# Two expert outputs read back and added inside the last expert item, and the last down chunk multiplied by output half

## What was changed

The read-back of `ybuf` moves from SyncE's queue, behind the first chunk after the items, to ScalarE's queue at step 8 of the last item's 42 steps. The additions of these rows (`add_experts`), which VectorE made after the last item, are made at its steps 14 and 22, and `last_slots` at step 10. In every item, the last chunk is multiplied first for output half 0, then for half 1; a new semaphore lets ScalarE copy half 0 as soon as its own matmuls are done.

```diff
-                if k == 0:
-
-                    sp.wait_ge(scattered, n_items * 16)
-                    for t in range(TT):
-                        rows2 = ybuf[t * 2 * P:(t + 1) * 2 * P, :]
-                        sp.dma_start(back[t], rows2.rearrange("(p k) n -> p k n", k=2)).then_inc(yb_in[t], 16)
...
             def y_out(i):
-                act.wait_ge(consumed, i * EXP_LOADS + (NSTATIC + EXP_LOADS))
                 act.wait_ge(scattered, i * 16 + 16)
                 for q in range(2):
+                    if q == 0:
+                        act.wait_ge(first_half, i + 1)
+                    else:
+                        act.wait_ge(consumed, i * EXP_LOADS + (NSTATIC + EXP_LOADS))
                     nc.scalar.activation(ysb[0:CAP, q * NC:(q + 1) * NC], bank(5 + q)[0:CAP, :], ACT.Copy).then_inc(y_ready, 1)
...
-            item(last_item, EXP_LOADS + 1)
+            def read_back(n):
+                if n == BACK_AT:
+                    act.wait_ge(scattered, last_item * 16 + 16)
+                    for t in range(TT):
+                        rows2 = ybuf[t * 2 * P:(t + 1) * 2 * P, :]
+                        act.dma_start(back[t], rows2.rearrange("(p k) n -> p k n", k=2)).then_inc(yb_in[t], 16)
+
+            item(last_item, EXP_LOADS + 1, read_back)
...
-            item(last_item, EXP_LOADS + 1)
-            last_slots()
-            add_experts(0)
-            add_experts(1)
+            def other_rows(n):
+                if n == SLOTS_AT:
+                    last_slots()
+                if n in ADD_AT:
+                    add_experts(ADD_AT.index(n))
+
+            item(last_item, EXP_LOADS + 1, other_rows)
             add_last(0)
             add_last(1)
...
-                        for c, q in [(c, q) for c in range(2) for q in range(2)]:
+                        for c, q in sorted(((c, q) for c in range(2) for q in range(2)), key=lambda v: v[1] if end else 0):
...
+                            if end and q == 0 and c == 1:
+                                last.then_inc(first_half, 1)
...
+BACK_AT = 8
+ADD_AT = [14, 22]
+SLOTS_AT = 10
```

More of the change, by code:

```diff
@@ L318, in trunk @@
         slot_ready, last_y = sem("slot_ready"), sem("last_y")
+        first_half = sem("first_half")
         consumed = sem("consumed")
@@ L885, in _, with item @@
             last_item = act.value_load(item_expert[0:1, ITEMS + 1:ITEMS + 2], min_val=NE - 1, max_val=ITEMS - 1)
-            def item(i, ahead):
+            def item(i, ahead, between=None):
                 for n, (kind, r, hf) in enumerate(EXP_ORDER):
@@ L903, in item @@
                         hi(n + LEAD, i)
+                    if between is not None:
+                        between(n)
                 y_out(i)
```

## What the kernel has to compute

```python
def moe_swiglu(u, w_router, w_gate, w_up, w_down):
    t = u.reshape(b * s, d)
    logits = jnp.dot(t, w_router, preferred_element_type=jnp.float32)
    top_logit, top_idx = lax.top_k(logits, TOP_K)          # TOP_K = 2, 8 experts
    top_w = jax.nn.softmax(top_logit, axis=-1)
    gate = jnp.einsum('tk,tke->te', top_w, jax.nn.one_hot(top_idx, N_EXPERTS, dtype=jnp.float32))
    out = jnp.zeros_like(t)
    for e in range(N_EXPERTS):
        out = out + gate[:, e:e + 1] * swiglu(t, w_gate[e], w_up[e], w_down[e])   # 1024 -> 3584 -> 1024
    return out.reshape(b, s, d)
...
h = h + moe_swiglu(rmsnorm(h, ffn_norm_gain[1]), ...)
h = h + (p[1] @ w_ple[1]) * jax.nn.sigmoid(rmsnorm(h, ple_norm_gain[1]) @ w_ple_gate[1])
return rmsnorm(h, final_norm_gain)
```

## The kernel as it stood

| | |
|---|---|
| time, median of 3 runs | 1524.87 us (1524.72 to 1527.93) |
| profiled execution | 1525.26 us, its span 1523.5 us |
| TensorE (PE) busy | 1503.0 us, 99% |
| VectorE (DVE) busy | 1224.3 us, 80% |
| ScalarE (ACT) busy | 988.7 us, 65% |
| TensorE's granted clock | 0.999 of full speed |
| chain that ended last | 95% PE, 3% DVE, 1% DMA, 1% ACT |

### Profiler output for the unedited kernel

One profiled execution on the slowest core, in us unless ns is written; L12 is line 12 of the kernel. 1 busy time (PEld: TensorE's weight loads), 2 busy tenths in 40 slices (PEclk: granted clock), 3 DMA queues, 4 the chain that ended last, 5 costly groups with the idle time before them and its releaser, 6 DMA issues.

```text
span 1523.5 us, 21228 instructions
## 1 busy us (share of the span) xinstructions
PE 1503.0 (99%) x7956; PEld 1266.0 (83%) x7956; DVE 1224.3 (80%) x1114; ACT 988.7 (65%) x855; POOL 73.5 (5%) x76
## 2 busy tenths in 40 slices
PE   7999999999999999999999999999999999999998
PEld 6988888888998887888888888888888888888876
DVE  5776545547686799888888889889988989889897
ACT  6544434435725576687786787687677786777666
POOL 5000000000000000000000000000000000010000
PEclk9999999999999999999999999999999999999999
DMA  9432765546533599999999999999999999999990
GB/s 303 143 112 83 255 200 190 192 154 205 167 111 123 175 336 348 374 381 377 381 379 380 378 379 381 375 378 387 368 381 385 372 380 389 368 383 387 372 389 30
DMA packets 206307, 451.41 MB, mean 296 GB/s; under 512 B 12488, under 2 KB 31504, under 8 KB 206000
## 3 DMA queue, kind: packets, MB, share of 16 engines
q1 hardware_dynamic: 200368, 439.22, 80.2%
q0 software_dynamic: 2400, 8.52, 1.6%
q10 hardware_dynamic: 3488, 2.99, 0.7%
HBM read 443.75 MB, written 6.95 MB: 296 GB/s over the span
## 4 chain that ended last, share of the span: by engine, by line
PE 95%; DVE 3%; DMA 1%; ACT 1%; issue 0%; SPq 0%; DVEq 0%; ACTq 0%
PE bank L1648 29%; PE bank L1650 28%; PE bank L1649 28%; DVE wlo L967 2%; PE bank L1739 2%; PE bank L2160 1%; PE bank L1846 1%; PE bank L1799 1%; PE bank L1643 1%; DMA raw<-in_w_exp_up_dram 1%; PE bank L1813 0%; DMA raw<-in_w_in_dram 0%; PE bank L1748 0%; PE bank L1773 0%; PE bank L2126 0%; PE bank L1788 0%
## 5 line engine op out<-in xcount | busy, mean ns | idle before, releaser
L967 DVE TENSOR_TENSOR wlo<-raw,whi 128x2048 fp32r<-128x2048 f32 x415 | 936.1, 2287 | 147.5 <-ACT whi L610 95.8
L610 ACT ACTIVATE whi<-raw 128x2048 fp32r<-128x2048 f32 x341 | 635.6, 1909 | 29.8 <-DMA raw<-in_w_exp_up_dram 13.8
L1648 PE MATMUL bank<-whi,uTh 128*128 128x512 f32 (+1 forms) x1304 | 512.1, 393 | 0.5 <-DVE uTl L1038 0.5
L1650 PE MATMUL bank<-whi,uTl 128*128 128x512 f32 (+1 forms) x1304 | 503.7, 386 | 0.0
L1649 PE MATMUL bank<-wlo,uTh 128*128 128x512 f32 (+1 forms) x1304 | 502.5, 385 | 0.0
L1650 PEld LDWEIGHTS bank<-whi,uTl 128*128 128x128 f32 x1304 | 244.9, 188 | 50.5
L1648 PEld LDWEIGHTS bank<-whi,uTh 128*128 128x128 f32 x1304 | 245.1, 188 | 48.6 <-DVE uTl L1038 0.7
L1649 PEld LDWEIGHTS bank<-wlo,uTh 128*128 128x128 f32 x1304 | 245.4, 188 | 46.5
L1648 PE MATMUL bank<-whi,hTr 128*128 128x512 f32 x528 | 207.4, 393 | 0.6 <-DVE hTr L1542 0.6
L1650 PE MATMUL bank<-whi,hTr 128*128 128x512 f32 x528 | 205.8, 390 | 0.0
L1649 PE MATMUL bank<-wlo,hTr 128*128 128x512 f32 x528 | 205.4, 389 | 0.0
(11 more groups left out here) (311 smaller groups left out, 1091.2 us busy)
## 6 DMA issues: line engine op xcount, KB each, us to landing
raw<-in_w_exp_gate_dram SPq DMA_DIRECT2D x112, 1024.0 KB, 5.5
raw<-in_w_exp_up_dram SPq DMA_DIRECT2D x112, 1024.0 KB, 5.9
raw<-in_w_exp_down_dram SPq DMA_DIRECT2D x112, 1024.0 KB, 5.1
raw<-in_w_in_dram SPq DMA_DIRECT2D x28, 1024.0 KB, 5.7
raw<-in_w_ffn_gate_dram SPq DMA_DIRECT2D x11, 1024.0 KB, 5.2
raw<-in_w_ffn_up_dram SPq DMA_DIRECT2D x11, 1024.0 KB, 5.1
raw<-in_w_ffn_down_dram SPq DMA_DIRECT2D x11, 1024.0 KB, 4.9
raw<-in_w_out_dram SPq DMA_DIRECT2D x8, 1024.0 KB, 5.3
```

Source lines behind the costliest of these rows:

```text
L610: nc.scalar.activation(whi[:, s % SPLIT, :], raw[:, s % RAW, :], ACT.Copy).then_inc(hi_a, 1)
L967: return V.tensor_tensor(wlo[:, n % RAW, :], raw[:, n % RAW, :], whi[:, n % SPLIT, :].bitcast(F32), ALU.subtract).then_inc(lo_ready, 1)
L1648: T.matmul(o, sth, mvh, start=start, stop=False)
L1650: return T.matmul(o, stl, mvh, start=False, stop=stop)
```

## Timing with the edit

Change in run time: +0.54%.

The changed kernel took 1534.11 us in the median of 6 runs (1531.95 to 1535.37), the kernel before 1525.08 us beside it: a ratio of 1.0054, 95% interval 1.0044 to 1.0064. The change makes the kernel slower: by 9.0 us between the medians, and by 6.7 to 9.8 us by the ratio's interval. The profiled execution took 1534.77 us, its span is 1533.0 us, 9.5 us more than that of before.

A forecast was written before the change was run, and what follows sets the result against it. TensorE was taken to set the pace, with no spare rate in the loads and in-order VectorE the point that bites. A 5 us stall minus 1 us at the end, with some buffer overlap, gave 3.7 us more: 1528.6 us, range 1524.4 to 1531.2.

The forecast's parts named there:

- first stall: Last item, row 2's transposes: chunk 18's late load and the first addition delay VectorE's product, stopping TensorE about 5 us.
- the second addition: VectorE's later addition in the last item: loads catch up during the stall, so it costs nothing or a few tenths.
- The discount for the buffers: Last item: some overlap of the late loads in the buffers, taken off 5 minus 1 to give 3.7 us more.
- The end: After the last chunk: half the eviction runs beneath the other half's matmuls and the additions are gone, saving about 1 us.
- the way to 1523.9 us: Last item: seven buffers and ScalarE's lead absorb the read-back, TensorE never waits; chances: faster 0.05, within 0.2% 0.41.

## Looking back

### Why the prediction was wrong, and what it had right

**The main cause.** Two pieces of work were put into a stretch in which TensorE sets the pace and the loads had no room for them and VectorE little, and they met in one place. The read-back, at the same 1.04 share of the transfer engines as before, made the weight loads late, by 4.7 us at the chunk that counts; VectorE, which works in order, then had a late chunk and two addition passes of 1.28 us ahead of a product that TensorE was waiting for. TensorE stood for 5.1 us at that point and for 1.5 us at a second one, and after both its granted clock was 0.50 for some microseconds, which cost another 3.0 and 1.8 us. The end gave back 1.3 us. With the item's start 0.7 us earlier that is 9.5 us of span in the profiled execution, and 1534.11 against 1525.08 us in the medians. The parts alone cost less: against 1525.54 us of the kernel before beside them, the kernel took 1529.31 us with the read-back moved and the additions left behind the item, 1529.80 us with unused passes of the additions' shape at steps 14 and 22 and no early read-back, 1528.22 us with the whole change but the additions at steps 16 and 28, and 1525.12 us with only the last chunk's new order.

**The step that failed.** The forecast was 1528.6 us, at most 1531.2: a first stall of 5 us, less 1 us at the end, less a little for the buffers. The direction and the first stall came out, the sum did not: it had no term for the clock behind a stall, which was 4.8 us, and put the second addition at "nothing or a few tenths", which was a wait of 1.5 us.

**The first stall: right in place and size.** The prediction said that the load of chunk 18 and the first addition would hold up VectorE's product of row 2 and stop TensorE for about 5 us ahead of its transposes; 5.1 us was measured. That it came out to a tenth is partly luck: its steps had the low part 4.2 us late, the passes at 2.6 us and the product with 1.8 us to lose, where 3.85, 2.80 and 1.58 us were measured; and it put the issue of the read-back near 1389 us, which the trace has at 1386.16. How the two parts add up the runs show to a tenth. After allowing for each trace's own start of the stretch, the product came 3.85 us later with the read-back alone, 2.80 us later with the unused passes alone, and 6.67 us later with both. The waits were 2.27, 1.22 and 5.09 us: each time 1.58 us less. So the product had about 1.58 us to lose, once (read straight from the kernel before, 1.48 us: it ended at 1409.26 and TensorE began the transposes at 1410.74). Each delay alone is reduced by that margin; of the two together it comes off only once. Each half of the change looked at alone would have seemed cheaper than it is.

**The cost of the stall: missed.** The prediction counted the stall and nothing after it. In the changed kernel's trace the matmuls behind it started 0.43 us apart in place of 0.23 until 1421.1, with the granted clock at 0.50, after TensorE had been idle for 5.1 us; behind the wait of 1.5 us there was a shorter such spell. Together 4.8 us, nearly as much as the first stall itself: this is the largest missing term. The Trainium skill, in "TensorE: Matmul & The Clock Gate", section "What's actually happening", says that the array's clock has two states, half rate by default and after idling, full rate when busy. This trace agrees: 1.00 ahead of both waits, 0.50 behind them, and 1.00 again later in the item. With the unused passes alone, and with the additions at steps 16 and 28, waits of 1.2 to 2.25 us left the clock at 1.00, so not every wait brings the fall.

**The second addition: wrong.** The prediction said that it "should cost nothing or a few tenths", since the loads would have caught up. It gave the loads as its only reason and did not name what else VectorE owes TensorE behind step 22. At step 25 VectorE selects the next item's rows, and TensorE needs that selection ahead of its matmuls at L2130. In the kernel before it ended about half a microsecond before TensorE came to it (1438.27 against 1438.74), so 2.6 us of additions ahead of it made a wait of 1.5 us even after VectorE had taken up 0.6 us of idle time. With the additions at steps 16 and 28 that wait did not occur; with unused passes at 14 and 22 and no early read-back it did.

**The discount for the buffers: wrong.** The sum took 0.3 us off for overlap of the late loads in the buffers, with no row that gives it a size; the stall came to 5.1 us with nothing taken off. Of the estimated 5.4 us of transfer 4.7 us arrived at ScalarE as lateness of chunk 18, with the read-back alone moved as with the whole change; where the other 0.7 us went no run shows. VectorE was 0.9 us behind ScalarE with its earlier low parts in the kernel before, which took up that much, and the remaining 3.85 us met the product.

**The end: right.** The prediction gave about 1 us; from the last chunk's eviction to the first norm's rows the changed kernel took 7.09 us in place of 8.35. The early eviction without the moved additions gained 0.2 us, as TensorE then waited 1.1 us for the norm. The gain needs both parts.

**A rival that fell.** That the read-back could be absorbed by the seven buffers, with TensorE never waiting, was given as the way to 1523.9 us. With the read-back alone moved, TensorE waited 2.27 us and the kernel took 1529.31 us against 1525.54, a ratio of 1.0019 (1.0009 to 1.0029). That the read-back goes through ScalarE's queue and the weights through SyncE's did not keep them apart: the weight loads came 4.7 us late all the same. The Trainium skill, in "DMA: Bandwidth & Descriptors", section "Queues, rings and completion order", says that the two issuers have rings of their own on the same 16 transfer engines, which take turns between them; ScalarE's waits for loads of 1.89, 1.29 and 0.71 us right behind the read-back agree with that.

**Open.** What decides whether a short wait brings the low clock is not settled: see the last section.

### What to carry to other kernels

Before work is moved into a stretch where the main engine is full, list what each in-order engine owes the main engine behind the new place, and how early each of those results is: here 1.58 us for one and half a microsecond for the other, while VectorE's idle time over a whole row (0.34, 1.25 and 0.60 us in the kernel before) would have suggested that 2.6 us is nearly free. Margins of that kind are spent once, so two small delays that meet on one result must be added before the margin is taken off. And a stall of TensorE may cost about as much again in its clock (3.0 us behind 5.1 and 1.8 us behind 1.5, where it fell), so a gain of 1 us at the end of a kernel is a poor exchange for a possible stall in its middle. Ask as well whether each such result is used at all: the second wait was for the rows of an item that never comes, and whether leaving that selection out of the last item saves the wait no run tried.

### What the runs showed of the hardware that was not expected

A wait of 1.5 us was followed by half clock in the changed kernel's profiled execution, and waits of 1.5 and 1.2 us were not in that of the kernel with unused passes. Likewise a wait of 2.27 us was followed by half clock (0.54 in the mean of 3 us) with the read-back alone moved, and one of 2.25 us by a clock of 1.00 with the additions at steps 16 and 28. The line of that last one, in the same columns as above:

```profile
1415.00:1418.00 3.00, 3.00 (x14) 2.45 (x14) 2.69 (x3) 2.52 (x4) 0.00 (x0) 1.00 1.05 385
```

So the length of the wait alone does not decide it. Part of the spread from run to run may come from there, and the granted clock recorded as the mean of each whole run bears on it: of the changed kernel's six runs the two with 0.998 took 1531.95 and 1532.88 us, the four with 0.996 took 1533.57 to 1535.37. With the read-back alone moved, the two runs with 0.999 took 1527.55 and 1527.83 us, but the three with 0.998 lie anywhere from 1526.38 to 1530.66, so the clock is not all of the spread; and a mean over a run does not say where in it the clock was low.
